# Both attentions of a two-layer backbone in smaller units, with two pairs of score banks in turn

## The chip, the cores and the metric

The kernel runs on one core of one Trainium2 chip. The metric is the time of one execution on the device, in microseconds (us); lower is better.

## The reference

The program is a two-layer backbone over 256 latent tokens and 256 context tokens of width 1024, all in 32-bit floats. Layer 0 mixes the tokens by a Fourier part and, beside it, a windowed attention, and then applies a dense SwiGLU. Layer 1 is a differential attention and then a SwiGLU of 8 experts, of which each token uses two. Only the two attentions are changed:

```python
def window_attention(q, k, v, kc, vc, sink):     # layer 0: 8 query heads, 2 kv heads, head size 64
    ...
    s_loc = jnp.where(valid[None, :, None, None], s_loc, NEG)
    ...
    p = jax.nn.softmax(jnp.concatenate([s_ctx, s_loc, s_sink], axis=-1), axis=-1)
    ...
def diff_attend(q, k, v, lam):                   # layer 1: 8 heads with two score maps each
    s = jnp.einsum('bqhcd,bkhcd->bhcqk', q, k).astype(jnp.float32) * (q.shape[-1] ** -0.5)
    p = jax.nn.softmax(s, axis=-1)
    w = p[:, :, 0] - lam * p[:, :, 1]
    return jnp.einsum('bhqk,bkhe->bqhe', w.astype(v.dtype), v)
```

In layer 0 the 256 latent tokens attend to 512 keys (their window and the context) and the 256 context tokens to the 256 context keys. Both have a sink score for each query head. In layer 1 only the latent tokens are queries, with 512 keys; the output of each head is then normalised by its own root mean square (`subln`).

## The kernel before

There is no scheduler. Each engine's program is written out by hand in a block of its own (`block.sync`, `gpsimd`, `scalar`, `tensor`, `vector`), and an engine executes its instructions in that order. Between engines only semaphores hold the order (`wait_ge`, `then_inc`).

**First attention (layer 0).** It goes through 8 groups g. A group is one tile of 128 queries (t = g // 2) with the four query heads j that share a kv head (kv = g % 2). Groups 0 to 3 have 512 keys, groups 4 to 7 have 256. For a group,

- TensorE computes scores into PSUM banks 0 to 3, one bank for each head, and for 512 keys adds the window mask by a product with the identity (`scores0`, L1086);
- VectorE takes row maxima of the four banks and makes the exponent's bias (`maxima0`, L1651);
- ScalarE computes the exponentials into `PR0` (`exps0`, L738) and the sink's exponential;
- VectorE forms the reciprocal of the sums and scales the probabilities (L1664 to L1667);
- TensorE transposes them (L1122) into banks 4 and 5, ScalarE copies those into `PT0` (L754), and TensorE multiplies with the values into bank 6 (this product is called PV below);
- ScalarE copies the result from bank 6 to `HT` as its high part (L762, semaphore `z_hi`), and VectorE subtracts that from bank 6 to get its low part (L1679, semaphore `z_lo`). TensorE's next PV waits for `z_lo`, since bank 6 is then free.

TensorE's order in a group is: conditioning products (`ada`), scores of the next group, transposes of this one, PV of this one. The conditioning products multiply a 1 MB block of `ada_w`, which SyncE loads, by a narrow stationary of 32 columns, in four column strips of the array. 16 of them lie in each attention; `ADA_ATT0` sets how many come with each group of the first. VectorE's order is: scale this group, maxima of the next, low part of this one.

**Second attention (layer 1).** Again 8 groups, each with one tile of 128 queries and two heads, so four score maps in banks 0 to 3. A score product there has 64 rows; products of a head's two maps stand in rows 0 to 63 and 64 to 127 of the array in turn. VectorE scales the first map of each head by its reciprocal sum, and then adds the second times its own reciprocal and minus lambda (L1750, L1753). Transposes (L1254), copies into `PT1` (L829, L832), PV into bank 6, and ScalarE's copy and sum of squares (L837, L842) follow. VectorE doesn't wait for PV in this attention, but for the squares in `sub_norm`, once after group 5 and once at the end.

**Around both.** The projections that follow an attention take their weights split into a high part (ScalarE, `hi_upto`, L619) and a low part (VectorE, `lo_upto`, L1479). In the last two groups of each attention such a split stands in both engines' programs. The projection of layer 0 (`B_MIXOUT`) starts when `z_lo` of the last group is there, the one of layer 1 (`B_DOUT`) when the normalised output has been transposed and split.

Of the kernel before, what the change touches and what calls it, by code (L numbers as in the profile page):

```python
# [15 lines left out]
F32 = mybir.dt.float32  # L16
# [6 lines left out]
P = 128  # L23
# [4 lines left out]
XT = 2  # L28
# [48 lines left out]
ADA_ATT0 = [3, 3, 2, 2, 2, 2, 2, 0]  # L77
# [39 lines left out]
def backbone(nc, x, c, ctx_in, c_ctx, ada_w, ada_b, norm_g, mix_in_w, mix_out_w, win_sink, diff_qkv_w,  # L117
# [111 lines left out]

    TRI, ROPE = T2[:, 0:256], T2[:, 256:448]  # L230
# [212 lines left out]
    def _(sp):  # L443
# [51 lines left out]
        def experts(rnd):  # L495
            if rnd == 0:
                sp.wait_ge(scores, 16)
# [35 lines left out]
    def _(pool):  # L533
# [49 lines left out]
        pool.wait_ge(pv_done, 8)  # L583
# [14 lines left out]
        pool.wait_ge(pv_done, 16)  # L598
# [11 lines left out]
    def _(act):  # L610
# [127 lines left out]
        def exps0(g):  # L738
            nk = 512 if g < 4 else 256
            act.wait_ge(negmax, g + 1)  # L740
            if g:
                act.wait_ge(p_tr, 4 * min(g, 4) + 2 * max(g - 4, 0))
            for j in range(4):
                act.activation(PR0[:, j, 0:nk], ps[:, j, 0:nk], ACT.Exp, bias=NEGM[:, j:j + 1], scale=SCALE,
                               accum_out=SUMS[:, j:j + 1])
            act.activation(ES[:], TS[:], ACT.Exp).then_inc(exps, 1)

        exps0(0)
        for g in range(8):
            nk = 512 if g < 4 else 256  # L750
            base = 4 * min(g, 4) + 2 * max(g - 4, 0)
            for c_ in range(nk // P):
                act.wait_ge(p_tr, base + c_ + 1)
                act.activation(PT0[:, c_, :], ps[:, 4 + c_ % 2, :],  # L754
                               ACT.Copy).then_inc(pt_even if c_ % 2 == 0 else pt_odd, 1)
            if g < 7:
                exps0(g + 1)
            if g >= 6:
                hi_upto(B_MIXOUT + g - 5)
            act.wait_ge(pv_done, g + 1)  # L760
            kv, t = g % 2, g // 2
            act.activation(HT[HD * kv:HD * kv + HD, 0, 4:8, t * P:t * P + P],  # L762
                           ps[HD * kv:HD * kv + HD, 6, :].rearrange("p (j q) -> p j q", j=4),
                           ACT.Copy).then_inc(z_hi, 1)
# [50 lines left out]
        def exps1(g):  # L815
            act.wait_ge(negmax, 8 + g + 1)
            if g:
                act.wait_ge(p_tr, 24 + 2 * g)
            for j in range(4):
# [5 lines left out]
        for g in range(8):  # L825
            t, hp = g // 4, g % 4
            act.wait_ge(p_tr, 24 + 2 * g + 1)
            act.wait_ge(pv_done, 8 + g)
            act.activation(PT1[:, 0:2, :], ps[:, 4, :].rearrange("p (c q) -> p c q", c=2),  # L829
                           ACT.Copy).then_inc(pt_even, 1)  # L830
            act.wait_ge(p_tr, 24 + 2 * g + 2)
            act.activation(PT1[:, 2:4, :], ps[:, 5, :].rearrange("p (c q) -> p c q", c=2),  # L832
                           ACT.Copy).then_inc(pt_odd, 1)
            if g < 7:
                exps1(g + 1)
            act.wait_ge(pv_done, 8 + g + 1)
# [1138 lines left out]
```

## Time and profile before

| What | Value |
|---|---|
| Median of 3 runs | 1974.8 us (1969.48 to 1976.64) |
| The profiled execution: its own time | 1977.56 us |
| The profiled execution: span of its instructions | 1975.8 us |
| TensorE busy | 1820.3 us, 92% of the span |
| VectorE busy | 475.0 us, 24% |
| ScalarE busy | 386.9 us, 20% |
| First attention, first score product to first product of the projection | 136.77 to 240.62 us |
| Second attention, the same | 803.76 to 909.49 us |

The shares are means over stages that differ. The two attentions are about a tenth of the span; in the rest TensorE works on projections and experts. The profile has a mean granted clock of TensorE for any stretch; 1.00 means 2.4 GHz and 0.50 means 1.2 GHz.

### The profile page before, as it was taken

The page shows a single profiled execution, that of the slowest core. Times are in us where ns is not written, and L with a number is a line of the kernel's source. Part 1 is how long each engine was busy: PE and PEld are TensorE (multiplying, and loading weights), DVE is VectorE, ACT ScalarE, POOL GpSimd, SP SyncE. Part 2 cuts the span into 40 slices and gives each one's busy share as a digit, 9 for nine tenths or more (in the row PEclk, how much of TensorE's full clock was granted, in tenths as well). Part 3 has the DMA queues.
Part 4 walks back from the last instruction along what each step waited for, and adds up shares of the span by engine and source line. Part 5 has one row for each costly group of instructions (what it writes and reads, how often), then busy time and mean ns, then how long its engine had stood idle before and what let it go on. Part 6 is the DMA issues. An engine that isn't in the chain of part 4 may idle for free. (4 is left out here: it accounts for less than half of the span.)

```text
span 1975.8 us, 35831 instructions
## 1 busy us (share of the span) xinstructions
PE 1820.3 (92%) x16214; PEld 1069.0 (54%) x16214; DVE 475.0 (24%) x762; ACT 386.9 (20%) x662; POOL 34.8 (2%) x71
## 2 busy tenths in 40 slices
PE   5999789999999889865799999999999999999995
PEld 2743478888888768544535345353443534435342
DVE  3313445222233663454310100101001010010103
ACT  3223433222232432342100000100001000010001
POOL 1000100000000000000000000000000000000000
PEclk8998899999999999987699999999999999999997
DMA  9255462332324232347599999999999999999970
GB/s 372 96 171 171 144 187 72 99 100 93 107 86 138 69 109 84 129 150 271 228 339 367 369 363 375 327 364 373 368 361 335 364 371 361 368 334 365 369 294 24
DMA packets 141160, 477.43 MB, mean 242 GB/s; under 512 B 11168, under 2 KB 35096, under 8 KB 122576
## 3 DMA queue, kind: packets, MB, share of 16 engines
q1 hardware_dynamic: 137344, 467.64, 64.5%
q0 software_dynamic: 3664, 7.48, 1.2%
q8 instruction: 129, 2.11, 0.4%
q14 instruction: 23, 0.19, 0.0%
HBM read 473.96 MB, written 1.13 MB: 240 GB/s over the span
## 5 line engine op out<-in xcount | busy, mean ns | idle before, releaser
L950 PE MATMUL ps<-w_hi,h_t 128*128 128x512 f32 (+1 forms) x960 | 298.2, 391 | 18.9 <-DVE h_t L1532 7.2
L950 PE MATMUL ps<-w_moe,h_te 128*32 128x256 f32 (+1 forms) x3520 | 296.6, 493 | 16.4 <-DVE residual L1876 16.4
L950 PE MATMUL ps<-h_t,w_hi 128*128 128x512 f32 (+1 forms) x768 | 222.5, 374 | 5.0 <-DVE h_t L1532 5.0
L950 PEld LDWEIGHTS ps<-w_moe,h_te 128*32 128x32 f32 x3520 | 113.2, 111 | 193.3 <-issue 138.9
L950 PE MATMUL ps<-w_raw,h_te 128*32 128x256 f32 (+2 forms) x3648 | 216.8, 396 | 0.0
L1479 DVE TENSOR_TENSOR w_lo<-w_raw,w_hi 128x2048 fp32r<-128x2048 f32 x58 | 132.9, 2292 | 349.0 <-ACT w_hi L619 348.5
L950 PEld LDWEIGHTS ps<-w_hi,h_t 128*128 128x128 f32 x960 | 182.6, 193 | 59.7 <-issue 8.3
L950 PE MATMUL ps<-w_lo,h_t 128*128 128x512 f32 (+1 forms) x480 | 186.9, 389 | 0.0
L1875 DVE TENSOR_TENSOR residual<-silu_g,ps 128x512 f32<-128x512 f32 (+1 forms) x32 | 19.8, 618 | 650.7 <-ACT silu_g L894 650.7
L619 ACT ACTIVATE w_hi<-w_raw 128x2048 fp32r<-128x2048 f32 x58 | 110.8, 1914 | 327.9 <-PE ps L950 319.4
L950 PEld LDWEIGHTS ps<-w_raw,h_te 128*32 128x32 f32 x3648 | 112.2, 110 | 100.9 <-issue 61.5
L950 PE MATMUL ps<-w_raw,work 128*32 128x512 f32 x1984 | 166.2, 487 | 0.0
L950 PEld LDWEIGHTS ps<-h_t,w_hi 128*128 128x128 f32 x768 | 141.9, 191 | 30.3 <-issue 5.6
L893 ACT ACTIVATE silu_g<-ps 128x512 f32<-128x512 f32 (+1 forms) x32 | 17.4, 544 | 655.1 <-PE ps L950 655.1
L950 PE MATMUL ps<-work 128*32 128x256 f32 (+6 forms) x752 | 137.7, 521 | 7.9 <-ACT p L820 4.9
L950 PE MATMUL ps<-h_t,w_lo 128*128 128x512 f32 (+1 forms) x384 | 143.6, 374 | 0.0
L950 PEld LDWEIGHTS ps<-w_raw,work 128*32 128x32 f32 x1984 | 62.0, 110 | 96.2 <-issue 77.1
L950 PEld LDWEIGHTS ps<-w_lo,h_t 128*128 128x128 f32 x480 | 92.7, 193 | 17.8
L950 PEld LDWEIGHTS ps<-work 128*32 128x32 f32 (+3 forms) x752 | 51.5, 135 | 75.1 <-issue 46.4
L950 PE MATMUL ps<-w_moe,work 128*32 128x512 f32 (+1 forms) x1088 | 91.0, 487 | 0.0
L950 PE MATMUL ps<-work,h_te 128*32 128x256 f32 (+1 forms) x1024 | 88.7, 493 | 1.0 <-ACT h_te L882 1.0
L950 PEld LDWEIGHTS ps<-h_t,w_lo 128*128 128x128 f32 x384 | 73.4, 191 | 12.6
(233 smaller groups left out, 1213.6 us busy)
## 6 DMA issues: line engine op xcount, KB each, us to landing
w_moe<-in_expert_in_w_dram SPq DMA_DIRECT2D x110, 1024.0 KB, 6.2
w_raw<-in_expert_out_w_dram SPq DMA_DIRECT2D x62, 1024.0 KB, 7.1
w_raw<-in_expert_in_w_dram SPq DMA_DIRECT2D x50, 1024.0 KB, 7.7
w_raw<-in_ada_w_dram SPq DMA_DIRECT2D x48, 1024.0 KB, 5.0
w_moe<-in_expert_out_w_dram SPq DMA_DIRECT2D x34, 1024.0 KB, 7.0
work<-in_expert_in_w_dram SPq DMA_DIRECT2D x32, 1024.0 KB, 7.2
w_raw<-in_expert_in_w_dram SPq DMA_DIRECT2D x64, 512.0 KB, 4.8
w_raw<-in_ffn_in_w_dram SPq DMA_DIRECT2D x44, 512.0 KB, 4.9
```

The lines of the kernel that those rows point to most:

```text
L619: act.activation(WHI[:, b % SPL, :], WRAW[:, slot_w[b], :], ACT.Copy).then_inc(hi_done, 1)
L893: act.activation(SIL[:, 0:h], ps[:, 0, 0:h], ACT.Silu)
L950: return pe.matmul(out_, l, r, start=first, stop=last, skip_group_check=True)
L1479: dve.tensor_tensor(WLO[:, b % SPL, :], WRAW[:, slot_w[b], :], WHI[:, b % SPL, :].bitcast(F32), ALU.subtract).then_inc(lo_done, 1)
L1875: dve.tensor_tensor(ACTN[:, 0:h], SIL[:, 0:h], ps[:, 1, 0:h], ALU.mult)
```

## The change

Both attentions now go through 16 units u instead of 8 groups. A unit has two score maps, in banks 0 and 1 for even u and in banks 2 and 3 for odd u.

- First attention: a unit is one tile of queries (t = u // 4) and query head j (u % 4) of both kv heads. The two score products have the rows 0 to 63 and 64 to 127 of the array. Transposed probabilities of kv head 0 go to bank 4 and those of kv head 1 to bank 5. The two PV products of a unit have the array's two column halves and write to partitions 0 to 63 and 64 to 127 of bank 6.
- Second attention: a unit is one head. VectorE no longer scales the first map. It adds the second map times `-lambda * sum0 / sum1` to the first, and ScalarE multiplies by `1 / sum0` when it reads bank 6.
- All engines' loops are written in another order. On TensorE the scores are those of two units ahead, and they and one `ada` stand between a unit's transposes and its PV. On VectorE the maxima of the next unit come ahead of the scaling of this one.
- The weight splits stand at u = 13 and 15 of the first attention and at u = 13, 14 and 15 of the second.

The core of the diff (ScalarE's loops change as TensorE's and VectorE's do):

```diff
-ADA_ATT0 = [3, 3, 2, 2, 2, 2, 2, 0]
+U0 = 16
+T0 = 32
+C0 = 16
+U1 = 16
...
 # TensorE, first attention
+        for u in range(U0):
+            t, nc_ = u // 4, 4 if u < 8 else 2
+            pe.wait_ge(prob_scaled, u + 1)
+            for kv in range(2):
+                if u:
+                    pe.wait_ge(pt_even if kv == 0 else pt_odd, u)
+                for c_ in range(nc_):
+                    ins = pe.transpose(ps[:, 4 + kv, c_ * P:(c_ + 1) * P],
+                                       PR0[:, 2 * (u % 2) + kv, c_ * P:(c_ + 1) * P], ID[:])
                 ins.then_inc(p_tr, 1)
+            if u < U0 - 2:
+                scores0(u + 2)
+            ada(2 * DK + u)
+            pe.wait_ge(z_lo, 8 + u)
+            pe.wait_ge(pt_even, u + 1)
+            pe.wait_ge(pt_odd, u + 1)
+            for c_ in range(nc_):
+                tk = c_ if t < XT else c_ + 2
+                for kv in range(2):
+                    ins = mm(ps[HD * kv:HD * kv + HD, 6, 0:P], V0[:, tk, HD * kv:HD * kv + HD],
+                             PTU[:, u % 2, kv, c_, :], c_ == 0, c_ == nc_ - 1)
             ins.then_inc(pv_done, 1)
...
 # ScalarE, first attention
+            if u in (13, 15):
+                hi_upto(B_MIXOUT + (u - 11) // 2)
+            act.wait_ge(pv_done, u + 1)
+            act.activation(HT[:, 0, 4 + j, t * P:t * P + P], ps[:, 6, 0:P], ACT.Copy).then_inc(z_hi, 1)
...
 # VectorE, first attention
+        for u in range(U0):
+            t, j, p, nk = u // 4, u % 4, 2 * (u % 2), 512 if u < 8 else 256
+            if u < U0 - 1:
+                maxima0(u + 1)
+            if u == 8:
+                ada_rows(2)
+            dve.wait_ge(exps, u + 1)
+            link(dve.tensor_tensor(RL[:, p:p + 2], SUMS[:, p:p + 2], ES[:, p:p + 2], ALU.add))
+            link(dve.reciprocal(RL[:, p:p + 2], RL[:, p:p + 2]))
+            for kv in range(2):
+                ins = dve.tensor_scalar(PR0[:, p + kv, 0:nk], PR0[:, p + kv, 0:nk], RL[:, p + kv:p + kv + 1], None,
+                                        ALU.mult)
             ins.then_inc(prob_scaled, 1)
+            if u == U0 - 1:
                 ada_rows(3)
+            if u in (13, 15):
+                lo_upto(B_MIXOUT + (u - 11) // 2)
+            dve.wait_ge(z_hi, 8 + u + 1)
+            dve.tensor_tensor(HT[:, 1, 4 + j, t * P:t * P + P], ps[:, 6, 0:P],
+                              HT[:, 0, 4 + j, t * P:t * P + P].bitcast(F32), ALU.subtract).then_inc(z_lo, 1)
...
 # TensorE, second attention
+            ins.then_inc(p_tr, 1)
+            if u < U1 - 2:
+                scores1(u + 2)
+            ada(4 * DK + u)
+            if u:
+                pe.wait_ge(o_raw, u)
+            pe.wait_ge(ready, C0 + u // 2 + 1)
+            for c_ in range(4):
+                ins = mm(ps[:, 6, 0:P], PT2[:, p, c_, :], V1[:, c_, h * P:(h + 1) * P], c_ == 0, c_ == 3)
             ins.then_inc(pv_done, 1)
...
 # VectorE, second attention
+        for u in range(U1):
+            p = 2 * (u % 2)
+            if u < U1 - 1:
+                maxima1(u + 1)
+            if u == 8:
+                ada_rows(4)
+            dve.wait_ge(exps, U0 + u + 1)
+            link(dve.reciprocal(RL[:, p:p + 2], SUMS[:, p:p + 2]))
+            link(dve.tensor_scalar(NRL[:, p:p + 1], RL[:, p + 1:p + 2], LAM[:, 0:1], SUMS[:, p:p + 1],
+                                   ALU.mult, ALU.mult))
+            dve.scalar_tensor_tensor(out=P1[:, p, :], in0=P1[:, p + 1, :], scalar=NRL[:, p:p + 1], in1=P1[:, p, :],
+                                     op0=ALU.mult, op1=ALU.add).then_inc(prob_scaled, 1)
+            if u >= 13:
+                lo_upto(B_DOUT + u - 12)
+            if u == 11:
+                dve.wait_ge(o_raw, 8)
                 sub_norm(0)
+        ada_rows(5)
+        dve.wait_ge(o_raw, U1)
         sub_norm(1)
```

**VectorE, first attention, one turn of its loop.** `row_recip` is the reciprocal of the sums, `work` the probabilities, `row_max`, `neg_max` and `sink_shifted` the maxima and biases, and `h_t` the low part of the output. Before:

```order
L1664 TENSOR_TENSOR row_recip<-row_sums,sink_exp 128x4 [waits exps]
L1665 RECIPROCAL row_recip<-row_recip 128x4 [waits dve_chain]
L1667 TENSOR_SCALAR work<-work,row_recip 128x512 [waits dve_chain]
L1667 TENSOR_SCALAR work<-work,row_recip 128x512 x3
L1654 TENSOR_REDUCE row_max<-ps 128x4 [waits scores]
L1655 SCALAR_TENSOR_TENSOR neg_max<-row_max,sink 128x4 [waits dve_chain]
L1657 TENSOR_TENSOR sink_shifted<-neg_max,sink 128x4 [waits dve_chain]
L1679 TENSOR_TENSOR h_t<-ps,h_t 64x4x128 [waits z_hi]
```

Of the change:

```order
L1648 TENSOR_REDUCE row_max<-ps 128x2 [waits scores]
L1649 SCALAR_TENSOR_TENSOR neg_max<-row_max,sink 128x2 [waits dve_chain]
L1651 TENSOR_TENSOR sink_shifted<-neg_max,sink 128x2 [waits dve_chain]
L1661 TENSOR_TENSOR row_recip<-row_sums,sink_exp 128x2 [waits exps]
L1662 RECIPROCAL row_recip<-row_recip 128x2 [waits dve_chain]
L1664 TENSOR_SCALAR work<-work,row_recip 128x512 [waits dve_chain]
L1664 TENSOR_SCALAR work<-work,row_recip 128x512
L1672 TENSOR_TENSOR h_t<-ps,h_t 128x128 [waits z_hi]
```

The maxima stood between the scaling and the low part. Now they stand behind the low part of the unit before, and ahead of the scaling.

**TensorE, first attention, one turn with 256 keys.** `w_raw,cond_stationary` are the conditioning products, `work 128x256` the scores, `ident,work` the transposes, and the last rows are PV (64 output partitions). Before:

```order
L950 MATMUL ps<-w_raw,cond_stationary 32x512 [waits landed5]
L950 MATMUL ps<-w_raw,cond_stationary 32x512 x3
L950 MATMUL ps<-w_raw,cond_stationary 32x512 [waits landed0]
L950 MATMUL ps<-w_raw,cond_stationary 32x512 x3
L950 MATMUL ps<-work 128x256 [waits exps]
L950 MATMUL ps<-work 128x256 x3
L1122 MATMUL ps<-ident,work 128x128 [waits pt_even,prob_scaled]
L1122 MATMUL ps<-ident,work 128x128 x3
L1122 MATMUL ps<-ident,work 128x128 [waits pt_odd]
L1122 MATMUL ps<-ident,work 128x128 x3
L950 MATMUL ps<-work 64x512 [waits pt_even,z_lo]
L950 MATMUL ps<-work 64x512 [waits pt_odd]
```

Of the change:

```order
L1117 MATMUL ps<-ident,work 128x128 [waits pt_even,prob_scaled]
L1117 MATMUL ps<-ident,work 128x128
L1117 MATMUL ps<-ident,work 128x128 [waits pt_odd]
L1117 MATMUL ps<-ident,work 128x128
L952 MATMUL ps<-work 128x256 [waits exps]
L952 MATMUL ps<-work 128x256
L952 MATMUL ps<-w_raw,cond_stationary 32x512 [waits landed5,ada_out]
L952 MATMUL ps<-w_raw,cond_stationary 32x512 x3
L952 MATMUL ps<-work 64x128 [waits pt_odd,pt_even,z_lo]
L952 MATMUL ps<-work 64x128 x3
```

Scores and conditioning products stood ahead of the transposes, and PV right behind these. Now they stand between transposes and PV, and nothing stands between PV and the next transposes.

**TensorE, second attention, one turn.** `ident,p` are the transposes, `work,pt` is PV. Before:

```order
L950 MATMUL ps<-w_raw,cond_stationary 32x512 [waits landed4]
L950 MATMUL ps<-w_raw,cond_stationary 32x512 x3
L950 MATMUL ps<-w_raw,cond_stationary 32x512 [waits landed5]
L950 MATMUL ps<-w_raw,cond_stationary 32x512 x3
L950 MATMUL ps<-work 128x512 [waits exps]
L950 MATMUL ps<-work 128x512 x3
L1254 MATMUL ps<-ident,p 128x128 [waits pt_even,prob_scaled]
L1254 MATMUL ps<-ident,p 128x128 x3
L1254 MATMUL ps<-ident,p 128x128 [waits pt_odd]
L1254 MATMUL ps<-ident,p 128x128 x3
L950 MATMUL ps<-work,pt 128x128 [waits pt_odd,pt_even,o_raw]
L950 MATMUL ps<-work,pt 128x128 x7
```

Of the change:

```order
L1249 MATMUL ps<-ident,p 128x128 [waits pt_even,prob_scaled]
L1249 MATMUL ps<-ident,p 128x128 x3
L952 MATMUL ps<-work 128x512 [waits exps]
L952 MATMUL ps<-work 128x512
L952 MATMUL ps<-w_raw,cond_stationary 32x512 [waits landed4]
L952 MATMUL ps<-w_raw,cond_stationary 32x512 x3
L952 MATMUL ps<-work,pt 128x128 [waits pt_even,o_raw]
L952 MATMUL ps<-work,pt 128x128 x3
```

The scores moved from ahead of the transposes to behind them, and are of two units ahead.

## Rows read from the trace of the kernel before

**Rows 1.** Busy time by stretch (span, busy us and count by engine, TensorE's clock, DMA).

```profile
136.77:240.62 103.85, 92.27 (x368) 39.09 (x369) 41.49 (x84) 43.12 (x108) 11.43 (x23) 0.87 0.39 134
803.76:909.49 105.73, 66.70 (x401) 39.75 (x401) 57.79 (x95) 52.49 (x135) 7.27 (x14) 0.83 0.51 191
909.49:1975.80 1066.31, 1010.74 (x12442) 468.56 (x12442) 122.69 (x255) 94.44 (x213) 1.04 (x2) 0.97 0.89 332
```

**Rows 2.** Timeline, first attention, start of its groups (start us, length us, engine, line).

```profile
145.47 4.77 PE L950 MATMUL ps<-w_raw,cond_stationary 128*32 128x512 f32 x24
160.67 3.26 PE L1122 MATMUL ps<-ident,work 128*128 128x128 f32 x16
```

**Rows 3.** Timeline, first attention, groups with 512 keys.

```profile
178.31 3.65 PE L950 MATMUL ps<-work 128*64 128x512 f32 x8
...
181.89 1.92 PE L950 MATMUL ps<-w_raw,cond_stationary 128*32 128x512 f32 x16
...
183.34 0.16 DVE L1664 TENSOR_TENSOR row_recip<-row_sums,sink_exp 128x4 f32<-128x4 f32 x1
...
183.74 1.12 PE L950 MATMUL ps<-work 64*128 64x512 f32 x2
183.75 1.67 DVE L1667 TENSOR_SCALAR work<-work,row_recip 128x512 f32<-128x512 f32 x4
...
184.79 0.49 PE L950 MATMUL ps<-tables,ident 128*128 128x128 f32 x2
...
191.90 3.65 PE L950 MATMUL ps<-work 128*64 128x512 f32 x8
```

**Rows 4.** Timeline, first attention, groups with 256 keys.

```profile
209.02 1.10 PE L1122 MATMUL ps<-ident,work 128*128 128x128 f32 x8
209.13 1.22 DVE L1654 TENSOR_REDUCE row_max<-ps 128x4 f32<-128x1024 f32 x1 [0.87 <-PE ps L950]
...
210.78 0.47 ACT L744 ACTIVATE work<-ps,neg_max 128x256 f32<-128x256 f32 x1
...
214.30 1.14 DVE L1667 TENSOR_SCALAR work<-work,row_recip 128x256 f32<-128x256 f32 x4
...
216.07 1.09 PE L1122 MATMUL ps<-ident,work 128*128 128x128 f32 x8
```

**Rows 5.** Groups of instructions with their shapes (count, busy us, mean ns of one, idle before).

```profile
L842 ACT ACTIVATE tables<-ps 128x128 f32<-128x128 f32 x16 | 4.4, 298 | 0.0
L1876 DVE TENSOR_TENSOR residual<-silu_g,ps 128x128 f32<-128x128 f32 x8 | 2.2, 279 | 0.0
L1753 DVE SCALAR_TENSOR_TENSOR p<-p,row_recip_lam 128x512 f32<-128x512 f32 x16 | 11.3, 748 | 0.3
L619 ACT ACTIVATE w_hi<-w_raw 128x2048 fp32r<-128x2048 f32 x58 | 110.8, 1914 | 327.9 <-PE ps L950 319.4 <-DMA w_raw<-in_mix_in_w_dram 8.5
L1479 DVE TENSOR_TENSOR w_lo<-w_raw,w_hi 128x2048 fp32r<-128x2048 f32 x58 | 132.9, 2292 | 349.0 <-ACT w_hi L619 348.5
```

**Rows 6.** Busy time by stretch of 3 us, end of first attention (columns as in rows 1).

```profile
238.00:241.00 3.00, 0.93 (x3) 0.34 (x3) 2.54 (x2) 2.39 (x2) 1.58 (x3) 0.95 0.27 101
241.00:244.00 3.00, 3.00 (x10) 2.39 (x9) 2.29 (x1) 0.12 (x1) 0.00 (x0) 0.61 0.88 221
244.00:247.00 3.00, 3.00 (x12) 2.37 (x12) 0.00 (x0) 0.00 (x0) 0.00 (x0) 0.82 1.01 283
```

**Rows 7.** Timeline, second attention: first scores, transposes of three groups, PV.

```profile
803.76 1.99 PE L950 MATMUL ps<-work 64*128 64x512 f32 x8
...
849.12 1.09 PE L1254 MATMUL ps<-ident,p 128*128 128x128 f32 x8 [0.35 <-DVE p L1753]
...
857.18 1.09 PE L1254 MATMUL ps<-ident,p 128*128 128x128 f32 x8 [0.34 <-DVE p L1753]
...
859.10 2.02 PE L950 MATMUL ps<-work,pt 128*128 128x128 f32 x16 [0.83 <-ACT pt L832]
...
884.11 1.97 PE L1254 MATMUL ps<-ident,p 128*128 128x128 f32 x8 [5.85 <-DVE p L1753]
```

More of the change, by code:

```diff
@@ L496, in experts @@
             if rnd == 0:
-                sp.wait_ge(scores, 16)
+                sp.wait_ge(scores, U0 + U1)
                 for n in range(RING):
@@ L736, in _ @@
             act.activation(QT0[:, j, :], ps[:, (j + 1) % 4, :], ACT.Copy).then_inc(qk_evac, 1)
[L738 to L746, printed above, removed]
@@ L748, in _, with exps0 @@
-        exps0(0)
[L749 to L764, printed above, removed]
+        def exps0(u):
+            p, nk = 2 * (u % 2), 512 if u < 8 else 256
+            act.wait_ge(negmax, u + 1)
+            if u >= 2:
+                act.wait_ge(p_tr, 2 * u - 2)
+            for kv in range(2):
+                act.activation(PR0[:, p + kv, 0:nk], ps[:, p + kv, 0:nk], ACT.Exp, bias=NEGM[:, p + kv:p + kv + 1],
+                               scale=SCALE, accum_out=SUMS[:, p + kv:p + kv + 1])
+            act.activation(ES[:, p:p + 2], TS[:, p:p + 2], ACT.Exp).then_inc(exps, 1)
@@ L1084, in _, with scores0 @@
             ins.then_inc(qk_tr, 1)
-        def scores0(g):
-            t, kv = g // 2, g % 2
-            p0 = HD * kv
-            if g == 0:
+        def scores0(u):
+            t, j, p = u // 4, u % 4, 2 * (u % 2)
+            if u == 0:
                 pe.wait_ge(qk_evac, 5)
-            else:
-                pe.wait_ge(exps, g)
-            for j in range(4):
-                q_ = QT0[p0:p0 + HD, j, t * P:(t + 1) * P]
+            if u >= 2:
+                pe.wait_ge(exps, u - 1)
+            for kv in range(2):
+                q_ = QT0[HD * kv:HD * kv + HD, j, t * P:(t + 1) * P]
@@ L1131, in _ @@
             ins.then_inc(pv_done, 1)
-        pe.wait_ge(z_lo, 16)
+        pe.wait_ge(z_lo, 8 + U0)
         linear(B_MIXOUT, HT, [range(4)], 0, step=2)
@@ L1273, in _ @@
             ins.then_inc(o_tr, 1)
-        pe.wait_ge(z_lo, 20)
+        pe.wait_ge(z_lo, 12 + U0)
         linear(B_DOUT, ZT, [range(2)], 0, step=2)
@@ L1659, in _, with maxima0 @@
[L1659 to L1680 removed]
+        def maxima0(u):
+            p, j, nk = 2 * (u % 2), u % 4, 512 if u < 8 else 256
+            dve.wait_ge(scores, u + 1)
+            link(dve.tensor_reduce(MX[:, p:p + 2], ps[:, p:p + 2, 0:nk], AX_X, ALU.max))
+            link(dve.scalar_tensor_tensor(out=NEGM[:, p:p + 2], in0=MX[:, p:p + 2], scalar=-SCALE,
+                                          in1=SINKU[:, j, :], op0=ALU.mult, op1=ALU.min))
+            dve.tensor_tensor(TS[:, p:p + 2], NEGM[:, p:p + 2], SINKU[:, j, :], ALU.subtract).then_inc(negmax, 1)
```

214 lines of the change are left out of this document (72 added, 142 removed).

## Prediction, made before the changed kernel had been run

> **What bounds the kernel now.** I read the stretches first, since an average over the kernel says nothing of an attention. In the first attention TensorE is busy for 92.27 of 103.85 us, in the second for 66.70 of 105.73, and in all that follows for 1010.74 of 1066.31 [rows 1]. So the experts wait for nothing but the work before them, and a shift of an attention's end reaches the end of the kernel in full. Then the timeline, for one turn of each loop. With 512 keys one PV follows the other in 191.90 - 178.31 = 13.6 us [rows 3], and TensorE's own work fills that: two conditioning blocks 1.92, four heads with 1.05 us of scores and some 0.42 of mask each, 16 transposes 2.2, PV 3.65. With 256 keys a turn takes 216.07 - 209.02 = 7.05 us [rows 4]. VectorE's scaling (1.67 us from 183.75) runs while TensorE does the next scores (from 183.74) [rows 3]: that is the overlap to keep an eye on. In the second attention a turn takes 857.18 - 849.12 = 8.06 us, of which TensorE's work is 1.92 of conditioning [rows 3] and 1.99, 1.09 and 2.02 of scores, transposes and PV: it stands only 1.0 us [rows 7].
>
> **The change, first attention.** What a unit (two heads) costs TensorE at the full clock: 8 transposes 1.10 [rows 4]; two score products in the array's two row halves, for which the second attention has the price, four products (counted as 8 passes) in 1.99 us, so 1.0 for two [rows 7]; two mask products 0.9, as 0.49 each with a little overlap [rows 3]; one conditioning block 0.96, half of 1.92 [rows 3]. PV is 16 passes of 128 columns in two column halves. No row has that shape. In the second attention 16 passes over the full array take 2.02 us [rows 7]: the upper bound. Full overlap of the halves gives 1.0: the lower one. Four column strips do overlap, since 16 conditioning passes of 512 columns take 1.92, 0.12 each, where PV's passes of as many columns take 3.65 / 8 = 0.46 [rows 3]. I take 1.2. The sum is 5.2 us (5.0 to 6.0), against 6.8 us for two heads now. If TensorE still set the pace, this would be a gain.
>
> It does not. VectorE now does, in this order: low part of unit u, maxima of u+2, scaling of u+1. The low part waits for PV of u, and the next transposes wait for the scaling. The scores and the conditioning block that used to cover the scaling have moved ahead of PV. So from the end of a PV to the next transposes TensorE has nothing: ScalarE's copy of 128x128, 0.30, and VectorE's low part of as many, 0.28 [rows 5]; maxima and bias 1.65, from the reduction at 209.13 to the exponential at 210.78 [rows 4]; reciprocal 0.41, from 183.34 to 183.75, and two of four scalings, 0.84 [rows 3]; four hand-overs, some 0.2. Together 3.7 us. A turn takes 5.2 + 3.7 = 8.9 us where two heads now take 6.8.
>
> With 256 keys: transposes 0.55, scores 0.5, conditioning 0.96, PV 0.65 (0.5 to 1.0), together 2.7 us. The gap is 0.30 + 0.28 + 1.1 (a reduction half as long, an estimate) + 0.41 + 0.57 (half of 1.14 [rows 4]) + 0.2 = 2.9. That is 5.6 us, against 3.5 now.
>
> *The clock.* At the end of this attention TensorE stood for 2.07 us before the projection; it was busy 0.93 of 3 us, the granted clock fell to 1.2 GHz soon after the projection had begun (0.61 in the next 3 us) and came back some 3 us later, 0.82 in the next [rows 6]. A gap of 3.7 us in every turn is longer, so I expect 1.2 GHz at the start of each turn. At 1.2 GHz 24 conditioning passes take 4.77 us, so a block 1.59 instead of 0.96 [rows 2], and 8 transposes 1.97 instead of 1.09 [rows 7]; by that 5.2 becomes 9.2. I take 4.3 us of a turn at the low clock: they do 2.4 us' worth of work, the rest takes 2.8, and the turn is 4.3 + 2.8 + 3.7 = 10.8 us. With 256 keys a turn's work is 4.7 us at the low clock, little more than those 3 us, so I leave it at 1.2 GHz in most turns: 7.3 us, of at most 7.6.
>
> The opening gets shorter. Transposes begin at 160.67 now [rows 2], because four heads' scores, their maxima and exponentials go first, and then the next four heads' scores. Of the change: two units' scores 4.4, maxima of the second 1.7 and scaling 1.3, so 136.8 + 7.5 = 144.3. Then 8 turns of 10.8, less 5 since the last two compute scores for 256 keys: 225.7. Five of 7.3 and a bias addition of 0.7: 262.9. At u = 13 a split stands in the chain (ScalarE 1.9 and VectorE 2.3 [rows 5], ScalarE's part ahead of its copy from bank 6): 8.6. The last two: 5.5 and 6.2. The projection starts at 283.2 instead of 240.6: **+42.6 us**. What lies beside this is hidden: the same 16 conditioning blocks at one per turn, ScalarE with 3 us of work in 8.9, and POOL's stores and gate rows, which are late by the same amount but have 30 us of projection ahead of their use.
>
> **Second attention.** VectorE waits for no PV here. Its chain is transposes 0.55, scores of u+2 1.0, maxima of u+2 1.45, then scaling of u+1, which stands behind them: reciprocal and factor 0.45 and one addition 0.75 [rows 5], and hand-overs 0.2. That is 4.4 us for a head, against 8.06 / 2 = 4.03 [rows 7]. TensorE has 3.5 us of work in that, so the clock stays. ScalarE's circle (copy and squares after PV 0.9, exponentials 1.5, copy 0.6, PV 1.0, hand-overs) is 4.2, just under (sizes as in [rows 4, 5]). The scaling that was removed, 0.44 a head, is in this sum. Timeline: 803.8, opening 7.6 (an estimate: V copy and lambda 3.4, maxima 1.5, exponentials 1.5, scaling 1.2), first unit at the low clock 6.3, twelve turns of 4.44, bias addition 0.8, `sub_norm` with its two table loads 2.3 (an estimate): transposes of u = 13 at 874.1. Then each of three units has ScalarE's high part behind its PV, VectorE's low part behind that, and the next unit behind both: 1.9 + 2.3 [rows 5] and the unit's own chain with nothing overlapped, 11.4 and 10.9 us. The last ones: to the low part 10.1, bias 0.7, normalisation and transposes to the projection 8. The projection starts at 915.2, not 909.5: **+6 us**. There were two such splits before, which is why the last transposes came 884.11 - 857.18 = 27 us after those of two groups before, not 16 [rows 7]; the third one now stands ahead of the output instead of behind it and saves 5 there, which is in the sum.
>
> **A rule that speaks against the change.** The array's mode changes in each unit: two row halves, full, four column strips, two column halves, full. In the trace, one head's scores and the change to the mask take 184.79 - 183.74 = 1.05 us for two passes of 512 columns, and PV's passes of as many columns take 0.46 each, so a change of mode costs at most some 0.15 us there [rows 3]. The Trainium skill, "TensorEngine Tiling (Array Packing)", Key Properties, says that switching the tiling mode drains the engine. It gives no price; by it alone each of 16 units would have five drains, and at the row's 0.15 us that would be 12 us more than my sum, of which the single products' prices already hold a part.
>
> **Rivals.**
> - *The same chain, clock at 2.4 GHz throughout* (0.15). For it: the second attention has gaps of 1 us in each turn and keeps its clock. Against: a gap of 2.07 us lost it. Turns of 8.9 and 5.6: +17 in the first attention, +4 in the second, 1996 us.
> - *The same chain, 1.2 GHz throughout the first attention* (0.15). For: at the projection the low clock stayed through some 3 us of work without a gap [rows 6], and here every turn has one. Turns of 13 and 7.6: +60 and +6, 2041 us; with PV at its upper bound and the drains 2049.
> - *Faster: TensorE goes on setting the pace* (0.06). If VectorE finished maxima and scaling while TensorE still works, a turn would be 5.2 and 2.7, and the first projection would start near 213: -28; with the second attention at 3.5 us a head about -12, 1935 us. It decides as soon as the low part doesn't wait for PV of its own unit; the order of VectorE's rows says that it does.
> - *No difference* (0.04): gaps shorter than I price them and the clock kept, the opening's 16 us then pay for the turns.
> - *My forecast* (0.60): clock low at the start of each turn. Range of its own 2005 to 2035.
>
> **How the numbers follow.** The sum is made on the profiled execution: 1977.6 + 42.6 + 6 = 2026 us. Its own time is 2.8 us over the median of the three runs, so against 1974.8 I say 2023. The low end, 1991, takes in the high clock with PV at 1.0; the high end, 2048, the low clock throughout with the upper bound of PV. Outside are the faster case, no difference and a little beyond either end. About 0.5% (10 us) is what a measurement of this kernel can tell from no change: faster 0.06, same 0.04, slower 0.90.
>
> **What would show it.** In the first attention the idle time of TensorE before L1117 goes to VectorE's scaling, some 3.7 us in each of the first turns; the maxima start 0.3 us after `z_lo` though their scores have long been there; transposes follow in 9 to 13 us, then 5.6 to 7.6. The granted clock in that stretch falls from 0.87 to about 0.65. PV takes 1.0 to 2.0 us for 16 passes. In the second attention transposes follow in 4.4 us, and in about 11 at u = 13 and 14. The prediction is wrong if transposes come before the low part of the unit ahead of them, if the clock stays at 1.00, or if a turn is ruled by something else, such as a load of `ada_w`.

## The result, and the profile after

The changed kernel takes 2014.4 us (median of 4 runs, 2011.6 to 2017.0) where the kernel before, on the same chip, takes 1972.1 us (1969.3 to 1976.6): a ratio of 1.0205, 95% interval 1.0186 to 1.0223. It is slower by 42 us. The profiled execution took 2016.3 us, with a span of 2014.5.

First the stretches of the changed kernel, from each attention's first score product to its projection's first product, and the rest (columns as in [rows 1]); then two turns with 512 keys and five with 256.

```profile
138.36:277.85 139.49, 89.73 (x512) 42.54 (x512) 45.28 (x133) 47.23 (x132) 7.01 (x15) 0.74 0.31 99
841.00:950.91 109.91, 70.55 (x402) 35.74 (x401) 57.11 (x111) 56.28 (x143) 4.72 (x10) 0.83 0.54 192
950.91:2014.50 1063.59, 1010.68 (x12442) 469.49 (x12442) 122.76 (x255) 94.49 (x213) 3.62 (x7) 0.97 0.88 332
...
164.42:175.08 10.66, 7.25 (x41) 4.06 (x41) 2.86 (x8) 3.02 (x9) 0.00 (x0) 0.75 0.29 98
175.08:184.88 9.80, 6.39 (x40) 3.13 (x40) 2.87 (x8) 2.90 (x9) 0.00 (x0) 0.75 0.31 107
...
222.80:258.30 35.50, 22.43 (x120) 8.64 (x120) 10.32 (x40) 10.27 (x40) 1.37 (x3) 0.71 0.42 133
```

Against [rows 1] the first attention grew from 103.85 to 139.49 us, +35.6, and the second from 105.73 to 109.91, +4.2. Between them nothing moved: 240.62 to 803.76 was 563.14 us, 277.85 to 841.00 is 563.15. The first scores came 1.6 us later and the last stretch is 2.7 us shorter, in code that the change doesn't touch. These add up to the 38.7 us between the two spans. TensorE's busy time in the first attention hardly fell (92.27 to 89.73), although the same products take 65.7 us of it in low_later, below, where the clock stays up: the granted clock went from 0.87 to 0.74.

The timeline of one turn of the first attention, all three engines (L1117 transposes, L952 `work 64*128` scores, `tables,ident` mask, `w_raw` conditioning, `work 128*64` PV).

```profile
175.08 1.09 PE L1117 MATMUL ps<-ident,work 128*128 128x128 f32 x8 [3.41 <-DVE work L1664]
176.10 1.67 PE L952 MATMUL ps<-work 64*128 64x512 f32 x4
177.70 1.22 PE L952 MATMUL ps<-tables,ident 128*128 128x128 f32 x4
178.85 1.59 PE L952 MATMUL ps<-w_raw,cond_stationary 128*32 128x512 f32 x8
180.37 1.09 PE L952 MATMUL ps<-work 128*64 128x128 f32 x16
181.51 0.28 ACT L770 ACTIVATE h_t<-ps 128x128 fp32r<-128x128 f32 x1 [4.66 <-PE ps L952]
181.82 0.29 DVE L1672 TENSOR_TENSOR h_t<-ps,h_t 128x128 fp32r<-128x128 f32 x1 [6.80 <-ACT h_t L770]
182.03 1.21 DVE L1648 TENSOR_REDUCE row_max<-ps 128x2 f32<-128x1024 f32 x1
...
183.74 0.17 DVE L1662 RECIPROCAL row_recip<-row_recip 128x2 f32<-128x2 f32 x1
183.94 0.88 DVE L1664 TENSOR_SCALAR work<-work,row_recip 128x512 f32<-128x512 f32 x2
184.88 1.97 PE L1117 MATMUL ps<-ident,work 128*128 128x128 f32 x8 [3.42 <-DVE work L1664]
```

Read it downwards. TensorE works without a break from 175.08 to the end of PV near 181.5. Only then come ScalarE's copy, VectorE's low part, the maxima and the scaling, one behind the other, and the next transposes at 184.88 start when the scaling is done. VectorE had stood for 6.80 us: the scores whose maxima it takes at 182.03 had been ready since the mask's product ended, near 178.9. The clock can be read from lengths: the transposes take 1.09 or 1.97 us, the mask 1.22 here and 0.71 at the full clock. The granted clock, read in stretches of half a microsecond, is 0.50 from about 176.6 to 180.0 in this turn. It falls again at about 183.4, while TensorE stands, so that the next turn begins low (transposes 1.97) and stays low into its conditioning block, for some 5.3 us as the turn at 164.42 does.

The second attention: an ordinary turn, then the tail with the splits (L1249 transposes, L626 and L1473 high and low part of a weight block).

```profile
876.55 0.66 PE L1249 MATMUL ps<-ident,p 128*128 128x128 f32 x4 [0.61 <-DVE p L1749]
...
880.96 0.66 PE L1249 MATMUL ps<-ident,p 128*128 128x128 f32 x4 [0.61 <-DVE p L1749]
...
910.14 0.66 PE L1249 MATMUL ps<-ident,p 128*128 128x128 f32 x4 [0.61 <-DVE p L1749]
...
914.59 1.91 ACT L626 ACTIVATE w_hi<-w_raw 128x2048 fp32r<-128x2048 f32 x1
916.53 2.29 DVE L1473 TENSOR_TENSOR w_lo<-w_raw,w_hi 128x2048 fp32r<-128x2048 f32 x1 [6.44 <-ACT w_hi L626]
918.74 1.22 DVE L1728 TENSOR_REDUCE row_max<-ps 128x2 f32<-128x1024 f32 x1
...
921.38 1.12 PE L1249 MATMUL ps<-ident,p 128*128 128x128 f32 x4 [7.43 <-DVE p L1749]
932.47 1.12 PE L1249 MATMUL ps<-ident,p 128*128 128x128 f32 x4 [6.10 <-DVE p L1749]
```

A turn is 4.41 us (880.96 - 876.55), with 0.61 us of idle TensorE. From unit 13 on it is 11.24 and 11.09 us: ScalarE splits behind PV, VectorE behind ScalarE, and the maxima behind both.

### The profile page after: what moved, and what is told of

Same layout as the page of the kernel before. It is cut to its first block and busy times, and to the rows that moved or that the text cites. A ratio compares the mean times of both kernels' runs of the same rounds, so it can differ in the third digit from the quotient of the medians.

```text
span 2014.5 us, 36280 instructions
## 1 busy us (share of the span) xinstructions
PE 1821.6 (90%) x16358; PEld 1069.5 (53%) x16358; DVE 478.2 (24%) x826; ACT 394.5 (20%) x694; POOL 35.0 (2%) x71
## 5 line engine op out<-in xcount | busy, mean ns | idle before, releaser
L952 PE MATMUL ps<-w_hi,h_t 128*128 128x512 f32 (+1 forms) x960 | 299.0, 392 | 19.0 <-DVE h_t L1526 7.2
L952 PE MATMUL ps<-w_moe,h_te 128*32 128x256 f32 (+1 forms) x3520 | 298.3, 495 | 16.4 <-DVE residual L1867 16.4
L952 PE MATMUL ps<-h_t,w_hi 128*128 128x512 f32 (+1 forms) x768 | 222.5, 374 | 5.0 <-DVE h_t L1526 5.0
L952 PEld LDWEIGHTS ps<-w_moe,h_te 128*32 128x32 f32 x3520 | 113.9, 112 | 194.2 <-issue 140.4
L952 PE MATMUL ps<-w_raw,h_te 128*32 128x256 f32 (+2 forms) x3648 | 216.8, 396 | 0.0
L1473 DVE TENSOR_TENSOR w_lo<-w_raw,w_hi 128x2048 fp32r<-128x2048 f32 x58 | 132.9, 2293 | 345.4 <-ACT w_hi L626 344.9
L952 PEld LDWEIGHTS ps<-w_hi,h_t 128*128 128x128 f32 x960 | 183.2, 193 | 58.8 <-issue 8.3
L952 PE MATMUL ps<-w_lo,h_t 128*128 128x512 f32 (+1 forms) x480 | 187.4, 390 | 0.0
L626 ACT ACTIVATE w_hi<-w_raw 128x2048 fp32r<-128x2048 f32 x58 | 110.8, 1913 | 325.3 <-PE ps L952 316.6
L952 PE MATMUL ps<-w_raw,work 128*32 128x512 f32 x1984 | 166.2, 487 | 0.0
L952 PEld LDWEIGHTS ps<-w_raw,h_te 128*32 128x32 f32 x3648 | 112.7, 110 | 100.4 <-issue 61.3
L952 PEld LDWEIGHTS ps<-h_t,w_hi 128*128 128x128 f32 x768 | 141.9, 191 | 30.6 <-issue 5.6
L952 PE MATMUL ps<-h_t,w_lo 128*128 128x512 f32 (+1 forms) x384 | 143.6, 374 | 0.0
L952 PE MATMUL ps<-work 128*32 128x512 f32 (+6 forms) x896 | 123.6, 486 | 0.9 <-ACT work L743 0.9
L952 PEld LDWEIGHTS ps<-w_raw,work 128*32 128x32 f32 x1984 | 62.0, 110 | 96.2 <-issue 77.1
L952 PEld LDWEIGHTS ps<-w_lo,h_t 128*128 128x128 f32 x480 | 92.9, 194 | 17.9
L952 PE MATMUL ps<-w_moe,work 128*32 128x512 f32 (+1 forms) x1088 | 91.0, 487 | 0.0
L952 PE MATMUL ps<-work,h_te 128*32 128x256 f32 (+1 forms) x1024 | 87.4, 487 | 1.0 <-ACT h_te L884 1.0
L952 PEld LDWEIGHTS ps<-work 128*32 128x32 f32 (+3 forms) x896 | 51.9, 142 | 66.1 <-issue 52.7
L952 PEld LDWEIGHTS ps<-h_t,w_lo 128*128 128x128 f32 x384 | 73.5, 191 | 12.3
```

Of the source, the lines that this page charges most:

```text
L626: act.activation(WHI[:, b % SPL, :], WRAW[:, slot_w[b], :], ACT.Copy).then_inc(hi_done, 1)
L952: return pe.matmul(out_, l, r, start=first, stop=last, skip_group_check=True)
L1473: dve.tensor_tensor(WLO[:, b % SPL, :], WRAW[:, slot_w[b], :], WHI[:, b % SPL, :].bitcast(F32), ALU.subtract).then_inc(lo_done, 1)
```

## The experiments

My theory: in the first attention VectorE's low part waits for PV of its own unit and stands ahead of maxima and scaling, so a turn is one serial chain; the gap lowers the clock on top. In the second attention VectorE's chain of 4.41 us sets the pace. The rivals were the array's halves with their changes of mode, and the clock alone.

**second_only.** The first attention in groups of four as before, the second as changed.

```
-U0 = 16
-T0 = 32
-C0 = 16
+U0 = 8
+T0 = 24
+C0 = 12
```

(with the `exps0`, `scores0` and `maxima0` loops of the kernel before)

> The first attention as in the kernel before, the second one as in the changed kernel. My theory has two separate costs: a chain from PV over VectorE's low part, maxima and scaling to the next transposes in the first attention, +35.6 us from the first scores to the projection, and a VectorE chain of 4.41 us a head in the second, +4.2 us from its start to its projection. By it the first attention takes 104 us again, the second 110, and the whole is 3 to 6 us above the kernel before, ratio 1.002 to 1.003. Rival: the two attentions are tied (the low clock or the later stores of the first one cost the second something). Then the second attention alone would take 105 to 106 us and the ratio would be 1.000.

Measured: 1979.1 us against 1974.0, ratio 1.0027 (1.0016 to 1.0038). Its stretches:

```profile
136.85:236.37 99.52, 87.72 (x369) 36.93 (x369) 41.48 (x84) 42.89 (x108) 11.45 (x23) 0.90 0.40 140
798.97:910.10 111.13, 72.49 (x402) 36.52 (x401) 57.06 (x111) 56.28 (x143) 4.59 (x9) 0.82 0.54 190
```

The second attention costs 5.1 us by itself; the two are not tied. The first one is the code of before and yet 4.3 us shorter than in [rows 1], at a clock of 0.90 instead of 0.87: one trace of an attention is good to about 4 us, and medians must decide what is smaller.

**low_later.** The low part of unit u - 1 behind the scaling of unit u.

```
             ins.then_inc(prob_scaled, 1)
+            if u:
+                low_out(u - 1)
...
-            dve.wait_ge(z_hi, 8 + u + 1)
-            dve.tensor_tensor(HT[:, 1, 4 + j, t * P:t * P + P], ps[:, 6, 0:P],
-                              HT[:, 0, 4 + j, t * P:t * P + P].bitcast(F32), ALU.subtract).then_inc(z_lo, 1)
+        low_out(U0 - 1)
```

(`low_out` holds the removed lines.)

> The changed kernel with VectorE's low part of unit u - 1 taken behind the scaling of unit u, so that neither maxima nor scaling stands behind a wait for PV. Nothing else is changed: the same products in the same order on TensorE, the same array halves and changes of mode. My theory (the low part's wait for PV makes the turn serial, and the gap lowers the clock) expects turns of about 5.9 us with 512 keys (transposes 1.1, scores and mask 1.75, maxima 1.65, scaling 1.3 with hand-overs) and 3.3 to 3.5 with 256, a granted clock near 1.00 in the first attention, TensorE idle before the transposes for under 1 us a turn, the projection's start 50 to 55 us earlier than in the changed kernel (about 225), and 1955 to 1965 us in all, ratio 0.990 to 0.995 to the kernel before. Rival 1, the array's halves and the changes of mode are what costs: turns of 9 us or more stay and the ratio stays over 1.01. Rival 2, the low clock is the cause and not the wait: a low clock stays and turns come to 7 us or more, ratio about 1.00.

Measured: 1960.8 us, ratio 0.992 (0.990 to 0.994). Its first attention, then two turns of it on TensorE and VectorE:

```profile
136.79:221.70 84.91, 65.69 (x512) 33.76 (x512) 45.55 (x133) 43.59 (x132) 7.00 (x15) 0.94 0.50 162
```

```profile
150.41 1.09 PE L1117 MATMUL ps<-ident,work 128*128 128x128 f32 x8 [0.88 <-DVE work L1670]
151.43 1.13 PE L952 MATMUL ps<-work 64*128 64x512 f32 x4
152.49 0.71 PE L952 MATMUL ps<-tables,ident 128*128 128x128 f32 x4
153.13 1.07 PE L952 MATMUL ps<-w_raw,cond_stationary 128*32 128x512 f32 x8
153.24 1.22 DVE L1648 TENSOR_REDUCE row_max<-ps 128x2 f32<-128x1024 f32 x1 [2.69 <-PE ps L952]
154.12 1.09 PE L952 MATMUL ps<-work 128*64 128x128 f32 x16
155.16 0.88 DVE L1670 TENSOR_SCALAR work<-work,row_recip 128x512 f32<-128x512 f32 x2
155.96 0.28 DVE L1656 TENSOR_TENSOR h_t<-ps,h_t 128x128 fp32r<-128x128 f32 x1
156.09 1.09 PE L1117 MATMUL ps<-ident,work 128*128 128x128 f32 x8 [0.87 <-DVE work L1670]
```

Moving one instruction of 0.28 us takes 54 us off the changed kernel. Maxima now begin right behind the scores, at 153.24, while TensorE does conditioning and PV. The turn is 5.68 us (156.09 - 150.41), expected 5.9, and 3.39 with 256 keys. The clock is 0.94 over the attention, where I had said near 1.00: it is low in the opening and in the tail (transposes of 1.94 us at 143.31 and of 1.12 at 211.82), and the turns between have their full-clock lengths. The products and the changes of mode are those of the changed kernel, so the rival that blames them falls. A unit takes TensorE 5.68 - 0.87 = 4.81 us, less than the 5.2 of my sum.

**filler.** The chain left as it is, but TensorE given something to do in the gap.

```
             ins.then_inc(pv_done, 1)
+            for _ in range((4 if u < 7 else 3) if u < U0 - 1 else 0):
+                mm(ps[:, 4, 0:384], ID[:], QT0[:, 0, 0:384], True, True)
```

> The changed kernel with extra products behind each PV of the first attention (four of 384 columns into a score-transposes bank while that is free, three in the units with 256 keys; their results are never read). The serial chain stays as it is, but TensorE has something to do for about 2.6 us of the gap. My theory splits the loss in two: the chain by itself makes a turn 8.7 us (512 keys) and 5.5 (256), and the low clock adds the rest up to the measured 10.1 and 7.2. So I expect a granted clock of 0.95 or more in the first attention, turns of 8.7 and 5.6, the projection 20 to 25 us earlier than in the changed kernel, and a ratio of 1.008 to 1.011. Rival 1 (the clock doesn't matter, since the gap is VectorE's): turns stay at 10, or grow by the products that stick out, ratio 1.020 or more. Rival 2 (the clock is the whole loss): ratio at or under 1.003.

Measured: 1992.9 us, ratio 1.0094 (1.0078 to 1.0111). The first attention, and a turn:

```profile
136.73:252.29 115.56, 99.42 (x616) 51.37 (x616) 45.41 (x133) 46.26 (x132) 7.63 (x16) 0.99 0.37 119
```

```profile
161.28 1.09 PE L1117 MATMUL ps<-ident,work 128*128 128x128 f32 x8 [0.64 <-DVE work L1666]
...
166.03 2.85 PE L952 MATMUL ps<-work,ident 128*128 128x384 f32 x8
169.51 1.09 PE L1117 MATMUL ps<-ident,work 128*128 128x128 f32 x8 [0.64 <-DVE work L1666]
```

The turn is 8.23 us: the unit's 4.81 and a gap of 3.42, the same gap as in the changed kernel. With 2.85 us of useless products in it the clock stays at 0.99, and the kernel is 21.5 us faster than the changed one. So the two parts of the loss are separate: 21.5 us are the clock (23.4 if each kernel is taken against the kernel before on its own chip, 23.9 in the two first attentions), and the 32 us between this kernel and low_later are the chain (30.7 in the first attentions).

**halves_in_turn.** PV of one kv head, then of the other, instead of alternating.

```
-            for c_ in range(nc_):
-                tk = c_ if t < XT else c_ + 2
-                for kv in range(2):
+            for kv in range(2):
+                for c_ in range(nc_):
+                    tk = c_ if t < XT else c_ + 2
```

> The changed kernel with PV's products in another order: all of the first kv head, then all of the second, so that products in the array's two column halves no longer follow each other and can overlap only once. It measures what the halves are worth. In the changed kernel 16 PV passes take 1.09 us, as many as 8 full passes. If neighbouring passes in the two halves run at the same time, 16 passes now take 2.0 to 2.2 us at the high clock (a gap's length in the chain grows by 1.0 us with 512 keys and by 0.5 with 256), the first attention grows by 10 to 14 us, and the ratio is 1.025 to 1.028. Rival: a pass over half the array is as cheap by itself (0.07 us) whatever stands beside it. Then PV stays at 1.09 and the ratio at 1.020.

Measured: 2013.5 us, ratio 1.0205 (1.0187 to 1.0224), within some 4 us of the changed kernel, where I had expected 10 to 14 us more. A turn and its stretch:

```profile
172.20 1.97 PE L1117 MATMUL ps<-ident,work 128*128 128x128 f32 x8 [3.40 <-DVE work L1664]
...
175.80 0.71 PE L952 MATMUL ps<-tables,ident 128*128 128x128 f32 x4
...
177.44 1.58 PE L952 MATMUL ps<-work 128*64 128x128 f32 x16
```

```profile
172.20:182.42 10.22, 6.82 (x40) 4.09 (x41) 2.86 (x8) 3.01 (x9) 0.00 (x0) 0.83 0.30 103
```

PV did grow, from 1.09 to 1.58 us, half of what I had expected. Eight such turns would make 3.9 us, no more than the medians can tell. The turns tell more: their mean is 10.19 us (141.73 to 202.89, six turns) against 10.08, so 0.11 us more and not 0.49. The clock is back by the mask's product (0.71) in each of them, 0.83 where it was 0.75, and that paid for the rest. sfs_halves, below, asks again where the clock stays up.

**scores_first.** low_later, with the scores of unit u + 2 ahead of the transposes of unit u, in both attentions (the first one's edit; the second's is alike).

```
+            if u < U0 - 2:
+                scores0(u + 2)
             pe.wait_ge(prob_scaled, u + 1)
...
-            if u < U0 - 2:
-                scores0(u + 2)
             ada(2 * DK + u)
```

> The kernel low_later with the scores of unit u + 2 put ahead of the transposes of unit u on TensorE, in both attentions. In low_later a turn of the first attention was 5.69 us, of which TensorE stood 0.88 us for VectorE (3.39 and 0.52 us with 256 keys). If the chain transposes, scores, maxima, scaling is what holds low_later (my reading of it), TensorE now has the scores to do while VectorE scales and sets the pace: turns of 4.8 and 2.9 us, some 10 to 12 us less in the first attention. In the second attention TensorE needs 3.8 us a head, but ScalarE's own circle (exponentials 1.5, copy 0.6, wait for PV 1.2, copy and squares 0.9) needs 4.2, so that I expect only 0 to 3 us there. In all 1946 to 1951 us, ratio 0.986 to 0.989. Rival: ScalarE or the waits for exponentials hold the first attention too; then turns stay over 5.3 us and the ratio at 0.991.

Measured: 1941.6 us, ratio 0.9838 (0.9818 to 0.9858), 4 us under the range I had given. The first attention takes 72.5 us, 12.4 less than in low_later; its turns are 4.60 us (148.63 to 153.23, 157.82, 162.42), and no idle time is left ahead of the transposes up to unit 13. The second takes 105.2, 5.9 less, where I had allowed 0 to 3. Its turn:

```profile
790.47 0.37 ACT L842 ACTIVATE work<-ps,row_recip 128x128 f32<-128x128 f32 x1 [1.31 <-PE ps L952]
...
793.15 1.13 PE L952 MATMUL ps<-work,pt 128*128 128x128 f32 x8
...
794.32 0.37 ACT L842 ACTIVATE work<-ps,row_recip 128x128 f32<-128x128 f32 x1 [1.31 <-PE ps L952]
```

ScalarE's circle does set the pace, as I had said, but it takes 3.85 us and not 4.2: from the copy at 790.47 over squares, exponentials and the copy of the transposes 2.5 us, then PV and back. It is a narrow lead: TensorE's own products of a turn need some 3.7 us.

**splits_only.** low_later, with the weight splits out of the chain.

```
-            if u in (13, 15):
-                hi_upto(B_MIXOUT + (u - 11) // 2)
             act.wait_ge(pv_done, u + 1)
             act.activation(HT[:, 0, 4 + j, t * P:t * P + P], ps[:, 6, 0:P], ACT.Copy).then_inc(z_hi, 1)
+            if u in (12, 14):
+                hi_upto(B_MIXOUT + u // 2 - 5)
...
-            if u >= 13:
-                lo_upto(B_DOUT + u - 12)
+            if u >= 14:
+                lo_upto(B_DOUT + u - 13)
```

(and in the second attention ScalarE's third split behind the last square roots, and in the first the last bias addition behind the loop)

> The kernel low_later with the halving of the next projection's weights moved out of the chain: ScalarE's high parts behind its copy after PV instead of ahead of it, VectorE's low parts one unit later, the last ones behind the loop. My theory of the tails: in low_later unit 13 of the first attention takes 7.4 us instead of 3.4, since ScalarE's 1.9 and VectorE's 2.3 us stand one behind the other ahead of the maxima, and units 13 and 14 of the second 11 us instead of 4.4. I expect 3 to 5 us back in the first attention, 8 to 10 in the second, 1946 to 1951 us in all, ratio 0.986 to 0.989. Rival: the projection behind needs these parts just as early, so that the stall moves to its start; then the second attention gains under 3 us and the ratio is 0.990 to 0.992.

Measured: 1941.0 us, ratio 0.9833 (0.9814 to 0.9852). That is 5 us under the range I had given. The first attention takes 82.8 us (-2.1, which two traces of one code can differ by as well; expected 3 to 5), the second 93.9 (-17.1, twice what I had expected). Its last transposes, and the projection:

```profile
852.48 0.66 PE L1250 MATMUL ps<-ident,p 128*128 128x128 f32 x4 [0.61 <-DVE p L1755]
...
856.89 0.66 PE L1250 MATMUL ps<-ident,p 128*128 128x128 f32 x4 [0.61 <-DVE p L1755]
...
862.38 0.66 PE L1250 MATMUL ps<-ident,p 128*128 128x128 f32 x4 [0.45 <-DVE p L1755]
...
876.12 0.79 PE L953 MATMUL ps<-w_hi,z_t 128*128 128x512 f32 x1 [1.56 <-DVE z_t L1768]
```

Units 13 and 14 take 4.41 and 5.49 us instead of 11.24 and 11.09, and 13.7 us lie between the last transposes and the projection instead of 18.4. Two splits of 1.9 and 2.3 us had cost more than their own length in each unit, since they also undid the overlap.

**scores_first_splits and sfs_halves.** Both edits; and both with the PV order of halves_in_turn.

> Both edits at once, scores_first and splits_only: is there a version of the changed kernel that beats both? If the gains add, 1934 to 1940 us, ratio 0.980 to 0.983. If the tail's stall and the turn's idle time are the same time counted twice, 0.985 or more.

> The kernel scores_first_splits with the first attention's PV in the order of halves_in_turn (all of the first kv head, then all of the second). In halves_in_turn this made 16 passes 1.58 us instead of 1.09, but the time didn't change, while the low clock lay otherwise in the turns. Here TensorE should set the pace and the clock should stay at the upper level, so that the 0.5 us must show: with 512 keys +0.5 us in each of 8 turns, with 256 keys +0.25 in 8, some 6 us more than scores_first_splits, ratio 0.003 higher. Rival: it is hidden (another engine sets the pace), difference under 2 us.

Measured: 1920.7 us, ratio 0.9743 (0.9723 to 0.9762), and 1925.2, ratio 0.9751 (0.9731 to 0.9771). The first attentions of the two, and for each a PV with the two score products behind it (the timeline joins these in one row):

```profile
136.95:207.32 70.37, 63.11 (x512) 33.62 (x512) 46.05 (x132) 43.07 (x132) 4.83 (x10) 0.95 0.58 196
```

```profile
170.33 1.73 PE L953 MATMUL ps<-work 128*64 128x128 f32 x20
```

```profile
135.34:209.53 74.19, 66.89 (x512) 37.58 (x512) 46.25 (x132) 43.11 (x132) 4.86 (x10) 0.95 0.55 185
```

```profile
171.09 2.21 PE L953 MATMUL ps<-work 128*64 128x128 f32 x20
```

The gains of scores_first (19.3 us) and splits_only (19.9) add: 40.1 us off low_later (18.0, 18.6 and 38.9 if each is taken against the kernel before on its own chip). The first of the two kernels came out 13 us under the 1934 to 1940 that I had expected, since each gain had been larger than expected. The first of the two kernels is 52 us faster than the kernel before, 94 faster than the changed one. With PV's halves one after the other the same products take 2.21 us instead of 1.73, the turns with 512 keys 5.08 instead of 4.60, and the first attention 3.8 us more; the medians differ by 4.5, expected 6. With 256 keys the turns stay as they were, 2.81 and 2.80 us, and PV with its score products takes 1.30 and 1.29, so 8 passes gain nothing from alternating. Why is open.

**before_splits.** The kernel before, with only its own splits moved.

```
-            if g >= 6:
-                hi_upto(B_MIXOUT + g - 5)
             act.wait_ge(pv_done, g + 1)
...
-            if g >= 6:
-                lo_upto(B_DOUT + g - 5)
+            if g == 7:
+                lo_upto(B_DOUT + 1)
```

(ScalarE's high part stands behind its copy after PV in the first attention, and its last one behind the last square roots in the second; VectorE's low part in the first stands in the last group alone, with the last bias addition)

> The kernel before (groups of four, one pair of score banks per two heads as it was), with only its weight splits moved out of the chain: in both attentions ScalarE's high part behind its copy after PV, VectorE's low part behind the scaling of the last group. It asks what the units by themselves are worth once both kernels have this: in splits_only the same edit gave 20 us to the changed kernel. The kernel before had two such splits in each attention, with 6.7 us of idle TensorE ahead of the first one's last transposes and 12.5 and 14.4 us between transposes in the second, where 8.1 is a turn. I expect 5 to 7 us in the first attention and 8 to 12 in the second, 1955 to 1962 us, ratio 0.990 to 0.993. If that holds, the units are worth 30 us or more beside scores_first_splits (1920.7). Rival: all of the better version's gain is the splits; then this one comes to 1940 us or less, ratio 0.983 or less.

Measured: 1958.9 us, ratio 0.9916 (0.9902 to 0.9930).

```profile
137.37:235.10 97.73, 87.85 (x369) 37.34 (x369) 39.21 (x83) 40.58 (x107) 10.33 (x21) 0.91 0.38 137
797.66:892.42 94.76, 64.28 (x402) 36.94 (x401) 57.82 (x95) 52.28 (x135) 7.26 (x14) 0.87 0.53 193
```

16 us of the better version are to be had without the units. The new loops, units and order together, are worth the other 36 us: scores_first_splits is 52.0 us under the kernel before on its chip, before_splits 16.0 on its own. By these traces it is 27.4 in the first attention (97.73 to 70.37) and 8.3 in the second (94.76 to 86.42).

## Why the prediction was right

It said 2023 us, slower, and the measured 2014.4 lies in its range. By the profiled execution it said 2026 and 2016.3 came: 7.0 of the 10 us are the first attention, 1.8 the second, 1.1 the untouched parts.

- **The chain.** Right in its order and its place, and shown by low_later. The gap was 3.4 us where I had 3.7, with 256 keys 2.6 where I had 2.9.
- **TensorE's work in a unit.** Forecast 5.2, measured 4.81 in low_later. Mask (0.64, not 0.9) and PV (1.03 to 1.09, not 1.2) were the terms that I had too large. PV lies at its lower bound. For these 16 passes that hangs on the order of the two column halves: one after the other they take 1.58 us (halves_in_turn), alternating 1.09. That halves run side by side fits this, but the 8 passes of a unit with 256 keys show no such difference.
- **The turn at the full clock.** Forecast 8.9 and 5.6 us, measured in filler 8.23 and 5.49.
- **The clock.** It takes 10.08 - 8.23 = 1.85 us of a turn (mean of the six turns from 144.88 to 205.36), forecast 10.8 - 8.9 = 1.9. Its course was not as I had put it: not low at the start of each turn, but in every second one only after the transposes, and 0.74 over the attention where I had said about 0.65. I was right on the size, wrong on the granted clock and the pattern. The size is in part luck: I took 4.3 us of work at the low clock in a turn, and no row gave that length. Measured are 5.3 us in the turn at 164.42 and 3.4 in the next, 4.4 on the mean. With 256 keys turns took 7.1 us, forecast 7.3.
- **+42.6 us for the first attention** was made of an opening 1.0 us too long, eight turns 3.5 too long (222.80 - 144.88 = 77.9, forecast 81.4), five turns 1.7 and the tail 0.8 too long. Measured: +35.6.
- **The second attention.** Turn 4.41, forecast 4.44; transposes of unit 13 after 69.1 us, forecast 70.3; units of 11.24 and 11.09, forecast 11.4 and 10.9; the last 18.4, forecast 18.8. ScalarE's circle of 4.2 was really 3.85; it was hidden behind VectorE, so the sum didn't need it, but it made me expect too little of scores_first.
- **Changes of mode.** By the rule of the Trainium skill, "TensorEngine Tiling (Array Packing)", Key Properties, each unit would have five drains; I had priced these at 12 us in all as a bound. In low_later the conditioning block takes 0.99 us from its start to PV's (153.13 to 154.12), between two changes. In [rows 3] two blocks in a row take 1.85 us from their start to that of the next scores (181.89 to 183.74), also between two changes, where two single blocks would be 1.98. So a change costs there some 0.07 us, an estimate from unlike neighbours, and 80 of them some 5 us, which the prices of the single products already hold in part. The rule may hold, but the verdict doesn't hang on it: low_later has the same changes and is faster than the kernel before.
- **The rivals.** "Clock at 2.4 GHz throughout" was 1996 us in my sum, and filler, which makes it so, takes 1992.9. "TensorE goes on setting the pace" was to be decided as soon as the low part didn't wait for its own PV. That wasn't enough: low_later does it, and TensorE still stands 0.87 us in each turn for the scaling (1960.8 us). Only with the scores ahead of the transposes too, in scores_first, does TensorE set the pace of the first attention, and 1941.6 us came (forecast 1935).

## What to carry to other kernels

When a loop is cut into smaller units, write down for each engine the order of its instructions and look for the one that waits for this unit's last product and stands ahead of what the next unit's first product needs. Here one subtraction of 0.28 us in the wrong place turned a gain into a loss of 2%; what needs nothing new (scores two units ahead) belongs ahead of what waits. One-off work in a loop's tail, such as the splits, goes behind the scaling, and costs more than its length where it doesn't.

## What the runs showed of the hardware

- With a gap of 3.4 us in turns of some 10 us the granted clock was 0.75, and the turns alternated between 9.80 and 10.67 us; with a PV longer by 0.5 us it was 0.83 and the turns took 10.1 to 10.2. The mean turn grew by 0.11 us only. With the gap filled to 0.64 us the clock was 0.99.
- Useless products made the changed kernel 21.5 us faster.
- 16 PV passes of 128 columns into two column halves take 1.09 us when the halves alternate and 1.58 when they don't; for 8 passes the order made no difference.
